# Copying part of the weights to device memory as bf16 in the first group of tiles and reading the copies in the other two

## The edit

In the first group, 62 of the 96 slots are also written back from SBUF to a bf16 tensor in device memory: the feed-forward slots of the first layer from the ninth on, its down projection, the short convolution's input projection, and in the second layer the feed-forward slots from the ninth on and the down projection. GpSimd issues a store 6 loads after the slot's load (9 for the short convolution's). A stored slot takes its next load only after the store is done. In the second and third groups these 62 slots are loaded from the copies; the others still come from the float32 weights. The strings of the engines' orders and FILLS are changed in places (left out below); loads come in the same order as before.

```diff
+def store_lag(u):
+
+    return 9 if W_SC <= u < W_SCO else 6
+
+
+def stores(order):
+
+    last = {}
+    for at, (g, u, copy) in enumerate(order):
+        if g == 0 and at >= 34 and (u < W_SCO or u >= W_FF1 + 8):
+            last[u] = (g, u, copy)
+    return last
...
 class Slots:
...
         for key, ch in zip(order, fills):
             i = int(ch, 16)
             n[i] += 16
             self.of[key], self.before[key], self.value[key] = i, user.get(i), n[i]
+            if stored.get(key[1]) == key:
+                n[i] += 16
+                self.kept[key] = n[i]
             user[i] = key
...
+    wbf = nc.dram_tensor("wbf", [W_ALL, 128, SLOT], BF16, kind="Internal").ap()
...
+        stored = stores(order)
+        slots = Slots(order, FILLS, stored)
+        due = {}
+        for at, key in enumerate(order):
+            if key in slots.kept:
+                due.setdefault(at + store_lag(key[1]), []).append(key)
...
             def fetch():
                 for at, key in enumerate(order):
+                    for was in due.get(at, ()):
+                        pool.wait_ge(*landed(was))
+                        pool.dma_start(out=wbf[was[1]], in_=WR[:, slots.of[was], :]).then_inc(slot_moved[slots.of[was]], 16)
...
                         pool.wait_ge(*landed(before))
                         for done in spent(before):
                             pool.wait_ge(*done)
-                    pool.dma_start(out=WR[:, slots.of[key], :], in_=wts[key[1]]).then_inc(weights_in[slots.of[key]], 16)
+                        if before in slots.kept:
+                            pool.wait_ge(*kept(before))
+                    src = wts[key[1]]
+                    if key[0] and key[1] in stored:
+                        pool.wait_ge(*kept(stored[key[1]]))
+                        src = wbf[key[1]]
+                    pool.dma_start(out=WR[:, slots.of[key], :], in_=src).then_inc(slot_moved[slots.of[key]], 16)
```

More of the change, by code:

```diff
@@ L56 @@
 PE_ORDER = (
[L57 to L72, removed]
@@ L73 @@
-    "120407040003070501041003161217151114101316121507111014170302030203060500020301041615101213171611051002030704060105000203"
-    "071406010500121317141611121317150406010213171513071513001416150102130407100615111310051214111300021714110317141615111714"
-    "161511171400161501121704060300050114021607131015"
+    "p0a1a2a3a4e5e6b7b0e1e2a5a7q6b1f0b2f6b5e0f7f6e1e2e0a3a4b7c1d2c0c3b5f1c4f7b6g1f0g7g3f4g5d6d0d1c4c7h30502h6h001h405g3g600g7"
+    "0201g305d406d0d1d2c5c607h3h4h7h00102030405060700010203141516171410151601071204000305060201071400030405160201160710131415"
@@ new lines @@
+    "121610131401171502161013140117051610131407060012130412111503171211051712011702160700041306051102031700140615011712041513"
+    "101601170412151310061114071205030600010402070506030004010215070605000304021117151106101714130215010016170214030516111710"
+    "14161112101704130516011217101413151601121700040301050602070004p3010516020700040301a5a6121710a312a415e7q0e61102e304e71206"
+    "13151114121710131615c1c4c21710c31605g1g7g4g016011714161007141612131004d5061213000211130714160002170002110013020416d71113"
@@ new lines @@
+    "100206010304000206b103b4b0b112d0f6f4f2f5d106h4a3a2h7a0h5a1h304e7e2e503e607c4c205c0b6b3g4g7g2c1g504b5d7b6f2d0f103f4f2d511"
+    "h7h4d612h0h3110704050600021307110304150610121713110416151012171403010605000203010716050002030107050004060203011705000406"
+    "020311171510141612111705100416130211151700041216101311151712061013111507021013041105100607131214110003151214111512141115"
+    "021604070100050302040716011015131204171601100503040207060001050403021607000605010402031716100514111205171604030005010403"
@@ new lines @@
+    "00071501121413161017111502141613101211170506040302000115161715p61417131200150401070302000506140107a3a2a4a5101611101316e4"
+    "e5e1e217q01314060511121710c3c6c4c501b217b41503g110g6g2g11706151003071211151416f0b211b3d7f5f406f21301d0d4020316d507h611h0"
+    "h20405h60003a2a70104150006c3e217e1c5a0a1e40207e600010412c600c713g1g5g4b213g1b50006d7b312f1b41510f211f6f3d4d61215d70300h1"
+    "1214h5h31206h71402000115030614070210010503061407100214111503161712000411030516171004021103051406021307150600010403050207"
@@ new lines @@
+    "060001140305020704161011160011131516121103051612111612170106120417121712171013051102170610141513111207100405131112100316"
+    "170405010210060307140015110216031700021405111613100712150411060703000205040106030700050214060103040710051210160112140317"
+    "110503050006030207051006141113121715101614111203171015130601060106040201060007051412111610131417021106000305040702010600"
+    "031504070201161013151417161013120504070116101312061013050204100701131016150310121615001417121605041117120611171310121117"
@@ L76 @@
+    "131012111705131002141107030605000217041306151110"
 )
 ACT_ORDER = (
[L78 to L81, removed]
@@ L82 @@
-    "000000011001001110111100011111111111101110000011101010001100011110101111111101010111111010100001000000000000011001011011"
+    "ppppppzaqaqaaaaaaqaqbabbafaebaaabebbabababababbcgfbcbcccbbcbcbbcdcch00ddd00c000c0dc000c000c000d0cccdcdc0d0d00dhddgdddddd"
+    "d00010111111011111101111101011100100011011101111110011111000100001001000000000011101000011011111101011111101000010010110"
+    "0000101001100101101001100110000111001000011111101110110011111110p010p00pp1011q00q011aea0aa11aqqaa0aaa111111cccc1c1cg11c1"
@@ L83 @@
+    "ccc100000101110110000fb0bb0bhbdbbb0bdbdadd0da00adaaad00a0ead00d0caacccccccg0b0cbbfcb0bdbb0bb1b1dd1hd1d0011ddd10100d00000"
+    "d00000011001010110111100011111111111101110000011101010001100011110101111111101010111111010000011000000000000011001011011"
     "11001111111001010001100000000011100100010000000000010000110101011p11p101111110101111101111111pp10100110q0q1e1a1aaaa1aqaa"
-    "qa011ag01ccc11cccbcccc01101f1bbbbbbbbb10dhdd0d00dddddda01a0aea00aaaaa01caccg1cccbcccc000b0fbb1b1b1dbb0bb0h100d0dd01ddd00"
@@ L85 @@
-    "d00d00d00001100110001100000000100011001111001111101111100101110111111111000010111011001111110110011010111100111000000000"
-    "000110100010000100111111101011111011000101000110010100000010011000001000000000011011100011001100101101111111111111101101"
-    "001001101101111101010101011111011110111101110000011010000010000100101111111"
+    "qa011ag01ccc11cccbcccc01101f1bbbbbbbbb10dhdd0d00dddddda01a0aea00aaaaa01caccg1cccbcc0cc00b0fbb1b1b1dbb0bb0h100d0dd01ddd00"
+    "d00d00d00001100110001100000000100011001110011111101111100101110111111111000010111011001111110110011010111100111000000000"
@@ L88 @@
+    "000110100010000100111111010111111011000101000110010100000010011000001000000000011011100011001010101101111111111111101101"
+    "001001101101111101010101011111011110111101110000011000000110000010101111111"
 )
 DVE_ORDER = (
-    "ppppppppzpaazaaaaaabbbbbbbabaaeaaaqaeaqqqqqeqbqbebefbbecqbccbcbeccfcfcffefdededdedddfdcefffffcccccccgghg0g00ggdddg0000dd"
-    "ddd00000000ghhhhghghh0hgg0h0hh001111011001011111011100011011111111010111110010000111011000000001001001000000001010001101"
-    "00001101000101001010011011010000110100110101011111111111101111100111111110000111000000001100p101p0pp0pp0pppp1p1p1qp1011a"
@@ L93 @@
-    "11a0aaaqq1aaaq0110eqqq1qqqq1eq11cc1ccccc1ce111g10e1e11000001g11dge011000d0b0gbbbbbgbdb1ddddgdfqaaaaaaafaffhffceccccccchh"
-    "hhhebbbbbbb00beee0gedddddddgdgggfffgfffh000001hhh0011h00h001110010000000101010011100100001111101110111011001111111011011"
-    "011111010000000000001010000001000011101100011000010111011000100101010000000111000101000110101011100001111110100100001101"
+    "pppppzppppaazaaaaaabbbbbbbbaaeaaaaqaeqaqqqqeebqqbbeebfbcqbccbecbcfcfccffefdeddededddfdcefffffcccccccgghg0g00ggdddg0000dd"
@@ new lines @@
+    "ddd00000000hhghhhgghh0hgg0h0hh001111011001111101111000011011111111010111110010000111011000000001001001000000001010001101"
+    "00001101000101001010011011010000101100110110011111111111101111100111111110000111000000001100p101p0pp0pp0pppp1p1p1qp1011a"
+    "11a0aaaqq1aaaq0110eqqq1qqqq1eq11c1cccccc1ce111g10e1e11000001g11dge011000d0b0gbbbbbgbdb1ddddgdfqaaaaaaafaffhffceccccccchh"
+    "hhhebbbbbbb00beee0gedddddddgdgggfffgfffh000001hhh0011h00h001110010000000101010011100100001111101110111011001111111110011"
@@ L96 @@
+    "011111010000000000001010000010000011101100011000010111011000100101010000000111000101000110101011100001111110100100010101"
     "p1111p11p01p110011101p111p0pp0ppppp011111101a1aaaa1qaaqa0q11qqq1qqqq10q1qcceccccccccebbbb1bbb101ebgge01ee11ggddgd10ddddd"
-    "fgdd0f01f00aaffhaaaqaaaf01hh0chccc0hhcccce0cc1ee0bebbbebebbbgddggd1dddddg11dfdggf110fh0fff010h0h000h0000h010h10001000001"
-    "110100101110011001011101101111011111011110010011111100110100011000000000100000000001101010100100010110000100011011101101"
@@ L99 @@
-    "010100000010001111001111111111011110101110101111110101111111101000000011101111110111111100111101111110101011000011111111"
-    "01111111000101110110110111111010001001100011111111"
+    "fgdd0f01f00aaffhaaaqaaaf01hh0chccc0hhcccce0cc1ee0bebbbebebbbgddgg1ddddddg11gdfdgf110fh0fff010h0h000h0000h0101h0010000001"
```

(22 more changed lines are left out.)

## The computation

```python
D_MODEL, D_FF = 1024, 2816

def _rglru_block(x, ...):
    z = x @ w_in                                   # (B, T, 2*D_RNN)
    ...                                            # conv, two block-diagonal gates, linear recurrence
    y = (hs * jax.nn.gelu(gate)) @ w_out

def _shortconv_block(x, conv_buf, w_in, conv_w, w_out):
    z = x @ w_in                                   # (B, T, 3*D_CONV)
    ...
    y = (bg * c) @ w_out

def _swiglu(x, wg, wu, wd):
    return (jax.nn.silu(x @ wg) * (x @ wu)) @ wd

for i in range(DEPTH):                             # DEPTH = 2
    m = mixer_i(_rmsnorm(x, norm_mix_pre[i]))      # RG-LRU, then short convolution
    x = x + _rmsnorm(m, norm_mix_post[i])
    f = _swiglu(_rmsnorm(x, norm_ffn_pre[i]), ffn_w_gate[i], ffn_w_up[i], ffn_w_down[i])
    x = x + _rmsnorm(f, norm_ffn_post[i])
```

## The kernel as it stood

| what | value |
|---|---|
| median of 3 runs | 1,496.58 us (1,495.71 to 1,518.56) |
| the profiled execution, its own time | 1,499.6 us |
| span of its slowest core | 1,498.0 us |
| spans of its eight cores | 1,485.8 to 1,498.0 us |
| TensorE busy | 1,434.9 us (96%), 9,410 matmuls |
| VectorE, ScalarE busy | 762.0 us (51%), 732.6 us (49%) |
| TensorE in the chain that ended last | 84% |
| weight loads in that chain | 3% |
| TensorE waiting for weight loads | 10.7 us in 7 waits, longest 4.1 us |
| weight loads | 300 of 512.0 KB, 8.1 us to landing (median) |
| read from device memory, written | 329.63 MB, 9.17 MB |

### One profiled run, no edit

How to read it: one execution, slowest core, us unless ns; L and a number is a source line. 1 busy time by engine, 2 the same in 40 slices (tenths; PEclk the granted TensorE clock), 3 DMA queues, 4 the chain that set the end, 5 groups by cost and what they waited for, 6 DMA issues and landing times.

```text
span 1498.0 us, 24019 instructions; the slowest of 8 cores (1485.8 to 1498.0 us)
## 1 busy us (share of the span) xinstructions
PE 1434.9 (96%) x9410; PEld 921.2 (61%) x9410; DVE 762.0 (51%) x1362; ACT 732.6 (49%) x1261; POOL 158.7 (11%) x304
## 2 busy tenths in 40 slices
PE   4789999999999998999999999999999999999996
PEld 2445666665566665666666566666666666666664
DVE  3985210767643686432077587774542127763104
ACT  3996112436762695521344586786551234453122
POOL 2011110101011011011010101000101010101100
PEclk9989999999999999999999999999999999999998
DMA  9999785949496459779283967557959655565812
GB/s 173 156 150 162 123 128 84 141 73 179 96 153 103 81 91 188 160 124 155 47 140 54 188 125 135 99 96 154 173 107 162 117 79 106 97 129 93 146 31 90
DMA packets 48498, 183.08 MB, mean 122 GB/s; under 512 B 5376, under 2 KB 5632, under 8 KB 47872
## 3 DMA queue, kind: packets, MB, share of 16 engines
q0 software_dynamic: 43200, 157.31, 64.2%
q1 hardware_dynamic: 5184, 24.22, 5.0%
HBM read 329.63 MB, written 9.17 MB: 226 GB/s over the span
## 4 chain that ended last, share of the span: by engine, by line
PE 84%; DMA 6%; DVE 6%; ACT 2%; issue 1%; POOL 0%; SPq 0%; DVEq 0%; ACTq 0%; POOLq 0%
PE PS L141 84%; DMA WR<-wts 3%; DVE AR L141 2%; DMA Y<-xin 2%; DVE X L141 1%; DVE Y L141 1%; ACT SQ L141 1%; DVE HNT L141 1%; ACT RSTD L141 0%; DMA X<-xin 0%; ACT L141 0%; DVE G L141 0%; DVE SQ L141 0%; POOL WR L151 0%; ACT SIL L141 0%
## 5 line engine op out<-in xcount | busy, mean ns | idle before, releaser
L141 PE MATMUL PS<-HNT,WR 128*128 128x354 bf16 (+4 forms) x6144 | 949.9, 315 | 16.1 <-DMA WR<-wts 6.7
L141 PEld LDWEIGHTS PS<-HNT,WR 128*128 128x128 bf16 x6144 | 601.5, 98 | 347.5 <-DMA WR<-wts 10.1
L141 PE MATMUL PS<-AR,WR 128*128 128x354 bf16 (+1 forms) x2304 | 363.5, 315 | 11.3 <-ACT AR L141 11.3
L141 DVE TENSOR_TENSOR AR<-SIL,PS 128x354 bf16<-128x354 f32 (+1 forms) x264 | 134.4, 521 | 383.4 <-PE PS L141 268.4
L141 PEld LDWEIGHTS PS<-AR,WR 128*128 128x128 bf16 x2304 | 225.9, 98 | 135.8 <-issue 9.9
L151 POOL DMA_DIRECT2D WR<-wts x300 | 158.5, 531 | 1264.3 <-PE PS L141 1235.7
L141 ACT ACTIVATE SIL<-PS 128x354 f32<-128x354 f32 (+1 forms) x264 | 119.1, 466 | 334.7 <-PE PS L141 263.3
L141 ACT ACTIVATE SQ<-PS 128x354 bf16<-128x354 f32 (+1 forms) x192 | 90.4, 472 | 188.9 <-PE PS L141 170.6
L141 ACT ACT_TABLE_LOAD x104 | 133.4, 1283 | 27.5 <-DVE AR L141 14.1
L141 PE MATMUL PS<-G,WR 128*128 128x354 bf16 (+1 forms) x768 | 123.9, 317 | 4.6 <-DMA WR<-wts 4.1
L141 DVE TENSOR_TENSOR Y<-Y,RSTD 128x1416 f32<-128x1416 f32 (+2 forms) x50 | 78.6, 1572 | 76.3 <-ACT RSTD L141 76.2
(11 more groups left out here) (46 smaller groups left out, 450.1 us busy)
## 6 DMA issues: line engine op xcount, KB each, us to landing
WR<-wts POOLq DMA_DIRECT2D x300, 512.0 KB, 8.1
yout<-X SPq DMA_DIRECT2D x10, 712.0 KB, 11.3
Y<-xin SPq DMA_DIRECT2D x8, 712.0 KB, 9.6
HNT<-xin SPq DMA_DIRECT2D x4, 1424.0 KB, 15.6
X<-xin SPq DMA_DIRECT2D x4, 356.0 KB, 6.1
X<-xin SPq DMA_DIRECT2D x2, 712.0 KB, 13.8
yout<-X SPq DMA_DIRECT2D x4, 356.0 KB, 2.3
ostout<-OST SPq DMA_DIRECT2D x1, 408.0 KB, 2.9
```

What stands on the lines that cost most here:

```text
L141: ins = make(*args, **kw)
```

## A guess before measuring

The prediction took TensorE to bound the kernel. It summed 1,496.6 + 5 (stores ahead of late loads) + 3 (later slots, fuller queue) - 4 (reading copies) to about 1,500 us, range 1,489 to 1,514.

## On the chip

The kernel now needs 1.6% more time.

The changed kernel took 1,521.43 us (median of 5 runs), against 1,496.58 us before. The ratio is 1.0156, with a 95% interval of 1.0134 to 1.0177: slower by 1.6%. The ratio leaves out the runs in which half of the cores ran at a lower clock and took longer, so it is not quite the quotient of the two medians. The profiled execution took 1,518.71 us; its slowest core, shown here, has a span of 1,517.1 us.

A forecast was written before the change was run, and what follows sets the result against it.

The forecast's parts named there:

- The later groups can give back little: Second and third groups, where copies are read: 4.7 us idle and about 3.5 us of clock in 500-675, 2.5 in 675-850.
- the 4 us counted as a gain: Second and third groups: about 4 us gained in all from reading the copies, subtracted in the forecast.
- A float32 load costs 3.2 us of the 16 DMA engines, a store or a bf16 load 1.6: DMA queue: 64.2% of 1,498 us over 300 loads gives 3.2 us; 0.52 MB without the float32 side costs 1.6.
- Both stretches of the first group, 175 to 325 and 325 to 500 us, become full: First group: DMA engines go from 105 us to 154 of 150, and from 135 to about 175 of 175.
- Three stores ahead of the late loads near 135 us add 5 us: About 135 us, where a load is already 15.52 us in the chain: three stores ahead of such loads add 5 us.
- Fourteen slots give slack, so slots that come free later and a fuller queue cost only 3 us more: First group: stores are issued while the next load waits for its slot; later free slots and fuller queue add 3 us.
- The rival named in the prediction: First group: stores at 3.2 us add another 100 us, about 40 reach TensorE, 1,540 us; slower by over 2%: chance 0.08.

## Looking back

### Why the prediction was wrong

The forecast was 1,500 us, in a range of 1,489 to 1,514; the kernel took 1,521.43 against 1,496.58 us, 1.0156 times the time before (1.0134 to 1.0177).

The main cause: the 62 stores put their transfer time into the queue of the weight loads in the first group, which had no room for it where the loads come in bursts; loads landed late and TensorE waited. The stores alone, with the later groups reading float32, made the kernel 1.014 times as slow (1.012 to 1.016). Transfers of nearly the same engine time (85 us in all against the stores' 91), within device memory, with none of the stores' waits, gave 1.0117 (1.0099 to 1.0135). The stores with all their waits in place but an eighth of the bytes gave 0.9989 (0.9979 to 0.9999). So most of the loss follows the transfers.

The new waits have a share in one place. GpSimd loads a stored slot anew only after its store has ended, and around 480 to 545 us this held the loads back by 3.0 us on the average of the eight cores; in the run with transfers and no waits it was 0.0. What that is worth in the kernel's time stays open, since the intervals of 1.014 and 1.0117 overlap. It was not tried either whether stores on a queue of their own would do less harm.

That the time stayed within 2%, to which the forecast gave 0.90, doesn't bear out its sum: the stores alone cost about 21 us (0.014 of 1,497) where 8 were counted, and reading the copies gave back nothing where 4 were counted.

Point by point:

- **The later groups can give back little.** Right, and even the 4 us counted as a gain were too many. (The idle time over the four stretches from 175 to 850 us was 11.8 us, not the 11.9 of the forecast.) With one slot stored and all 124 later loads reading the copy, the queue had 204 us less to carry and the ratio was 1.0012 (0.9986 to 1.0037). From 675 to 850 us TensorE had been busy 172.5 of 175 us before.
- **A float32 load costs 3.2 us of the 16 DMA engines, a store or a bf16 load 1.6.** Right, or nearly. The stores alone added 1.5 us each, and the loads of the copies took 1.6 (the queue's 758 us, less 176 float32 loads at 3.2 us and a store, over 124).
- **Both stretches of the first group, 175 to 325 and 325 to 500 us, become full.** Right for the first: its DMA share went from 0.70 to 0.96. The second went from 0.77 to 0.84 only. The forecast added 40 us of stores there, some 25 of them; 14 were issued in it, and another 14 from 508 to 577 us, where the forecast had no stores.
- **Three stores ahead of the late loads near 135 us add 5 us.** Wrong. The first store was issued at 136.76 us, behind the late load; that load, of 133.75 us, took 14.97 us to land, against 15.52 before.
- **Fourteen slots give slack, so slots that come free later and a fuller queue cost only 3 us more.** This is the step that failed: the slack was not there, and the term of 3 us was far too small. Before the long run of 1,164 matmuls in the second group TensorE fell 16.7 us behind; its waits for weight loads grew from 10.7 to 23.0 us.

Why the slack was not there can be read off the issues. An average of 0.70 over 150 us hides that loads are released in bursts: a slot comes free only as TensorE finishes with it. In the kernel before, 18 loads went out from 157.2 to 221.7 us: 58 us of transfers in 65. In the kernel after, the same 18 went out from 155.6 to 220.1 us with a store behind each, 18 x (3.2 + 1.5) = 85 us of transfers in 68, of which the first nine pairs, 42 us, in 25. The queue had been empty (the store of 136.76 us landed at 152.6 us), and in this burst the loads took longer and longer to land, from 8.2 us for the first to 27 to 28.5 us for those issued from 185.6 to 215.3 us. TensorE waited until 243.3 us for the load issued at 215.25 us. In the kernel before, the same load was issued at 211.19 us and landed in 7.3 us, in place of 28.0: of the 24.8 us by which it came later, 4.1 lie in its issue and 20.7 in the queue.

From 319 to 335 us GpSimd issued six loads and six stores, 28 us of transfers, and right behind them this burst and this pause (the timeline of GpSimd in the kernel after; in brackets its idle time and what ended it):

```profile
341.93 0.53 POOL L165 DMA_DIRECT2D WR<-wts  x1 [6.17 <-PE PS L155]
343.14 0.53 POOL L165 DMA_DIRECT2D WR<-wts  x1 [0.68 <-PE PS L155]
...
361.55 0.53 POOL L165 DMA_DIRECT2D WR<-wts  x1 [1.87 <-PE PS L155]
365.44 0.53 POOL L165 DMA_DIRECT2D WR<-wts  x1 [3.36 <-PE PS L155]
406.10 0.53 POOL L165 DMA_DIRECT2D WR<-wts  x1 [40.13 <-PE PS L155]
```

Ten loads, 32 us of transfers, go out within 24 us, and then none for 40. No store is among them; the six just ahead of them still lie in the queue. The load of 365.44 us landed 29.68 us later, and TensorE stood still for it (TensorE's timeline after; the last row is the timeline of 395 to 401 us alone):

```profile
386.00 4.96 PE L155 MATMUL PS<-HNT,WR 128*128 128x354 bf16 x32
395.26 16.32 PE L155 MATMUL PS<-HNT,WR 128*128 128x354 bf16 x88 [4.29 <-DMA WR<-wts]
...
395.26 6.06 PE L155 MATMUL PS<-HNT,WR 128*128 128x354 bf16 x20 [4.29 <-DMA WR<-wts]
```

The 4.29 us are not all: 32 matmuls took 4.96 us ahead of the wait, and the first 20 behind it 6.06, twice as long for each. TensorE lost about 3 us more there to the lower of its two clocks, 1.2 in place of 2.4 GHz. The granted clock of the stretch from 325 to 400 us was 0.96, against 1.00 before.

The late loads are what a queue worked off in order would give. The store issued at 335.23 us, ahead of the ten loads, landed at 354.8 us. Ten loads of 3.2 us behind it make 386.8. In this time four loads of activations came on the other queue, 2.92 MB; by the 75 us that this queue took for 24.22 MB in the kernel before, they take 9 us, which makes 395.8, an estimate. The last of the ten landed at 395.12 us. In the kernel before, the same ten loads went out in 25 us, with no stores ahead of them, and the last took 15.66 us.

The Trainium skill, "DMA: Bandwidth & Descriptors", section "Two DMAs through the same engine are not ordered", says that within one queue of one engine descriptors start in order. By that rule a load waits out what was issued before it, and the trace agrees: the 46 loads and stores issued from 155 to 260 us landed in the order of their issue.

The rival named in the prediction, slots that run dry in the first group, is what happened, but not for its reason: it wanted a store to cost 3.2 us, and the stores did the harm at 1.5. Copies that did cost 3.3 us each, in the stores' places and without waits, brought 1.0627 (1.0581 to 1.0673), some 94 us, where the rival had counted 40.

A tempting reading of the trace holds only in small part. In the kernel after GpSimd waited 44.0 us for stores to end before it could load their slots anew, and the chain of waits ran through these stores. With the second layer's stores issued three loads sooner, and the later groups reading float32, that wait was 2.6 us, but the kernel was as slow as with the stores alone, 1.0146 (1.0119 to 1.0172): GpSimd waited 68.5 us for loads to land instead, so one wait was exchanged for another.

### What to carry to other kernels

Added transfers are priced against the queue's bursts and not against its mean share: add up what is issued between two pauses, times the engine time of each transfer, and compare it with the time until the last of it is needed. A change that takes load off the DMA engines in total can still lose, when it adds to a stretch where loads are already late and saves in one where the compute engine waits for nothing. Moving a long wait is not enough to test what it costs in a chain that runs through a full queue, since it may come back in another place. Two runs tell the causes apart: the same transfer time without the waits, and the same waits with few bytes.

### What the runs showed of the hardware

- With the loads beside them, a copy of 0.52 MB within device memory took 3.3 us of the 16 DMA engines by the queue's share, a store of as many bytes from SBUF 1.5 us, and a copy of half as many, 0.26 MB, 1.4 us. The first was expected to weigh about as much as a store.
- The same 62 stores added 91 us to the queue's time in one run and 117 in another, in which they were issued sooner, so such a price is not fixed.
- A load that converts float32 to bf16 took 3.2 us, and a bf16 load into a slot of the same size 1.6 us; of these two, the time goes with the bytes read.
